# First transfers and zero products moved into the first projection's stage; right-hand output weights gated by GpSimd

### Which function is being tuned?

```python
# start: first block, layer 0
h = rms_norm(x, ln1_gain[l])
proj = h @ w_in[l]
...
# end: second block, layer_cd, and the final norm
y_d = neighborhood_attn(q, k, v, ck, cv, rpb)
y = jnp.concatenate([y_c, y_d], axis=-1) * jax.nn.silu(z)
x = x + gate * (y @ w_out)
...
return rms_norm_2(x, final_norm_g)
```

### What was edited?

Four things change. The block with the first transfers goes: SyncE issues them at the head of the first projection's stage, GpSimd fills its constants there, VectorE clears a 128x128 piece of another buffer (`causal`) for the products of zeros, and there are nine such products in place of five. In the last attention's stage GpSimd multiplies the two ring buffers with the right-hand weights by the gate, 128x2048 each. In the last stage VectorE therefore adds the right-hand products to x without a multiplication by the gate. The output is stored in four halves, the left ones by SyncE and the right ones by ScalarE, where there were two whole tiles by SyncE.

```diff
@@ on_scalar, on_tensor (norm_programs) @@
-                    nc.scalar.copy(rstd[:, ROW_RSTD:ROW_RSTD + 1], minus_half[:, 0:1])
+                    act.wait_ge(zeros_here, 1)
+                    nc.scalar.copy(rstd[:, ROW_RSTD:ROW_RSTD + 1], zeros[:, 0:1])
...
-                    for _ in range(5):
+                    for _ in range(9):
                         nc.tensor.matmul(banks[:, 0, 0:P], zeros, zeros, start=True, stop=True)
@@ project_features, gpsimd @@
+                    pool.wait_ge(gates_here, 32)
+                    for half in (2, 3):
+                        i = first[next_key[key]] + half
+                        half_here(pool, i)
+                        here = ring[:, i % SLOTS, :].rearrange("p (k n) -> p k n", n=BANK)
+                        nc.gpsimd.tensor_tensor(here, here, gate_rows[:, 0, right].unsqueeze(1).broadcast_to(
+                            [P, KC // 2, BANK]), ALU.mult).then_inc(weights_gated, 1)
+                    pool.wait_ge(weights_gated, 2)
@@ first block @@
-                with nc.Block() as block:
-                    @block.sync
-                    def _(sp):
-                        sp.dma_start(ident[:], dram["ident"]).then_inc(ident_here, 16)
-                        for t in range(TT):
-                            sp.dma_start(x[:, t, :], dram["x"][:, t, :]).then_inc(x_tile_here[t], 16)
-                        sp.dma_start(feats[:], dram["feats"]).then_inc(feats_here, 16)
-
-                    @block.gpsimd
-                    def _(pool):
-                        nc.gpsimd.memset(flat[:], 0.0).then_inc(zeros_here, 1)
-                        nc.gpsimd.memset(minus_half[:], -0.5)
-                        nc.gpsimd.memset(kcT[:], 0.0)
-                        nc.gpsimd.memset(rpb_rows[:], 0.0)
-                        nc.gpsimd.memset(cond_pad, 0.0).then_inc(padded, 1)
+                def fill(pool):
+                    nc.gpsimd.memset(minus_half[:], -0.5).then_inc(padded, 1)
+                    nc.gpsimd.memset(cond_pad, 0.0).then_inc(padded, 1)
+                    nc.gpsimd.memset(flat[:], 0.0).then_inc(padded, 1)
+                    nc.gpsimd.memset(kcT[:], 0.0).then_inc(padded, 1)
+                    nc.gpsimd.memset(rpb_rows[:], 0.0).then_inc(padded, 1)
+                    pool.wait_ge(padded, 5)

                 def load_rest(sp):
+                    sp.dma_start(ident[:], dram["ident"]).then_inc(ident_here, 16)
+                    for t in range(TT):
+                        sp.dma_start(x[:, t, :], dram["x"][:, t, :]).then_inc(x_tile_here[t], 16)
+                    sp.dma_start(feats[:], dram["feats"]).then_inc(feats_here, 16)
                     for q in range(2):
                         load_first_part(sp, q)
...
-                    sp.wait_ge(padded, 1)
+                    sp.wait_ge(padded, 2)
@@ project_and_prepare @@
                 def _(pool):
+                    if first_load:
+                        fill(pool)
...
                 def _(dve):
+                    if first_load:
+                        nc.vector.memset(zeros, 0.0).then_inc(zeros_here, 1)
@@ project_and_norm @@
                     for t in tiles:
                         sp.wait_ge(left_normed, t + 1)
-                        sp.wait_ge(right_normed, t + 1)
-                        sp.dma_start(out[0, t * P:(t + 1) * P, :], finished[:, t, :]).then_inc(stored, 16)
-                    sp.wait_ge(stored, 16 * TT)
+                        sp.dma_start(out[0, t * P:(t + 1) * P, 0:BANK], finished[:, t, 0:BANK]).then_inc(stored, 16)
+                    sp.wait_ge(stored, 16 * 2 * TT)
...
+                    for t in tiles:
+                        act.wait_ge(right_normed, t + 1)
+                        act.dma_start(out[0, t * P:(t + 1) * P, BANK:2 * BANK], finished[:, t, BANK:2 * BANK]
+                                      ).then_inc(stored, 16)
...
-                        nc.vector.tensor_tensor(mixed[:, t, cols], banks[:, 4 * s + t, :], gate[:, cols],
-                                                ALU.mult).then_inc(gated, 1)
-                        dve.wait_ge(gated, n)
-                        nc.vector.tensor_tensor(x[:, t, cols], mixed[:, t, cols], x[:, t, cols],
-                                                ALU.add).then_inc(added, 1)
+                        product = banks[:, 4 * s + t, :]
+                        if s == 0:
+                            nc.vector.tensor_tensor(mixed[:, t, cols], product, gate[:, cols], ALU.mult).then_inc(gated, 1)
+                            dve.wait_ge(gated, n)
+                            product = mixed[:, t, cols]
+                        nc.vector.tensor_tensor(x[:, t, cols], product, x[:, t, cols], ALU.add).then_inc(added, 1)
```

More of the change, by code:

```diff
@@ L924, in project_features @@
                        "gate_turned", "gate_biased", "ctx_added", "channels_copied", "tokens_ready", "tokens_copied", "product_ready",
-                       "bias_masked", "fourier_gated", "fourier_high", *TURNED_SIGNALS, *CTX_ROW_SIGNALS, *CTX_SIGNALS,
+                       "bias_masked", "fourier_gated", "fourier_high", "weights_gated", *TURNED_SIGNALS, *CTX_ROW_SIGNALS, *CTX_SIGNALS,
                        *NORM_SIGNALS) as (
@@ L928, in project_features @@
                     gate_turned, gate_biased, ctx_added, channels_copied, tokens_ready, tokens_copied, product_ready,
-                    bias_masked, fourier_gated, fourier_high, *signals), nc.Block() as block:
+                    bias_masked, fourier_gated, fourier_high, weights_gated, *signals), nc.Block() as block:
                 own_signals, signals = signals[0:len(TURNED_SIGNALS)], signals[len(TURNED_SIGNALS):]
@@ L1938, in first_block @@
                                                 gn_gain, branch, find_angles, (ang, quarter), ((0, 1), [ln1]),
-                                                None if layer else load_rest,
-                                                flat[:].rearrange("p a l g -> p (a l g)")[:, 0:P])
+                                                None if layer else load_rest, None if layer else fill, causal[:, 0:P])
                         mixers(layer, sb2, proj, qn, kvn, pos_of)
@@ L1980, in project_and_prepare @@
         def project_and_prepare(layer, hidden, widths, proj, four, cosT, sinT, gn_gain, branch, find_angles,
-                                angles, norm_of, load_rest, zeros):
+                                angles, norm_of, load_rest, fill, zeros):
             key, n_slabs = ("w_in", layer), len(widths)
```

### What did one profiled run look like?

The page is one execution under the profiler, slowest core; times in us unless marked ns, Lnnn a source line. Parts: engine busy times, 40 slices in busy tenths (PEclk is TensorE's granted clock), DMA queues, the critical chain, the costliest instruction groups (busy, mean ns, idle before and its releaser), DMA issues. The chain is left out here.

```text
span 1076.1 us, 17324 instructions
## 1 busy us (share of the span) xinstructions
PE 1051.7 (98%) x6788; PEld 900.5 (84%) x6788; DVE 751.0 (70%) x1442; ACT 549.1 (51%) x993; POOL 63.4 (6%) x80
## 2 busy tenths in 40 slices
PE   8999999999999999999999999999999999999996
PEld 7877889899988886888998899888886687989865
DVE  5766757655556576777788888789898945824765
ACT  5543845544445454764444544452657833623563
POOL 1000000000000000001000000020051301000000
PEclk9999999999999999999999999999999999999998
DMA  9758056565564657325856566593326233943200
GB/s 344 263 197 344 3 157 195 162 201 191 192 196 163 196 196 266 120 84 185 185 196 196 160 199 197 189 305 133 110 93 260 78 118 107 257 140 118 60 21 40
DMA packets 55477, 183.33 MB, mean 170 GB/s; under 512 B 21092, under 2 KB 33764, under 8 KB 35940
## 3 DMA queue, kind: packets, MB, share of 16 engines
q1 hardware_dynamic: 55396, 182.22, 51.8%
HBM read 179.31 MB, written 2.90 MB: 169 GB/s over the span
## 5 line engine op out<-in xcount | busy, mean ns | idle before, releaser
L257 DVE TENSOR_TENSOR w_lo<-ring,w_hi 128x1024 fp32r<-128x1024 f32 x259 | 316.2, 1223 | 179.8 <-ACT w_hi L242 176.2
L242 ACT CAST w_hi<-ring 128x1024 fp32r<-128x1024 f32 x259 | 270.9, 1054 | 318.0 <-PE banks L313 317.5
L313 PE MATMUL banks<-f_hi,w_hi 128*128 128x256 f32 x512 | 144.0, 281 | 0.0
L313 PE MATMUL banks<-f_hi,w_lo 128*128 128x256 f32 x512 | 143.8, 281 | 0.0
L313 PE MATMUL banks<-f_lo,w_hi 128*128 128x256 f32 x512 | 143.8, 281 | 0.0
L313 PE MATMUL banks<-w_hi,u_hi 128*128 128x512 f32 x256 | 100.1, 391 | 0.0
L313 PE MATMUL banks<-w_hi,u_lo 128*128 128x512 f32 x256 | 99.9, 390 | 0.0
L313 PE MATMUL banks<-w_lo,u_hi 128*128 128x512 f32 x256 | 99.9, 390 | 0.0
L313 PEld LDWEIGHTS banks<-f_hi,w_hi 128*128 128x128 f32 x512 | 96.4, 188 | 0.7 <-DVE f_lo L444 0.2
L313 PEld LDWEIGHTS banks<-f_lo,w_hi 128*128 128x128 f32 x512 | 96.5, 188 | 0.5
L313 PEld LDWEIGHTS banks<-f_hi,w_lo 128*128 128x128 f32 x512 | 96.5, 188 | 0.0
(11 more groups left out here) (421 smaller groups left out, 2167.9 us busy)
## 6 DMA issues: line engine op xcount, KB each, us to landing
ring<-in_w_up SPq DMA_DIRECT2D x32, 1024.0 KB, 5.2
ring<-in_w_down SPq DMA_DIRECT2D x32, 1024.0 KB, 5.1
ring<-in_w_in SPq DMA_DIRECT2D x23, 1024.0 KB, 5.2
ring<-in_ab_ada SPq DMA_DIRECT2D x12, 1024.0 KB, 5.9
ring<-in_cd_ada SPq DMA_DIRECT2D x12, 1024.0 KB, 5.2
ring<-in_cd_in SPq DMA_DIRECT2D x12, 1024.0 KB, 5.6
ring<-in_w_out SPq DMA_DIRECT2D x8, 1024.0 KB, 7.5
ring<-in_ab_in SPq DMA_DIRECT2D x16, 512.0 KB, 4.8
```

What stands on the lines that cost most here:

```text
L242: nc.scalar.copy(w_hi[:, n % PARTS, :], part_source(key, q)).then_inc(hi_ready, 1)
L257: nc.vector.tensor_tensor(w_lo[:, n % PARTS, :], part_source(key, q), w_hi[:, n % PARTS, :].bitcast(F32), ALU.subtract).then_inc(part_read ...
L313: mm = nc.tensor.matmul(dst, a, b, start=first_one and i == 0, stop=last_one and i == 2, skip_group_check=shares_bank)
```

### How fast was the old version?

| what | value |
|---|---|
| median of 3 runs | 1077.88 us (1077.81 to 1078.22) |
| span of the profiled execution | 1076.1 us |
| PE busy | 1051.7 us (98%) |
| DVE busy | 751.0 us (70%) |
| ACT busy | 549.1 us (51%) |
| POOL busy | 63.4 us (6%) |
| HBM traffic | 169 GB/s over the span |

### What was expected?

TensorE was taken to bound nearly the whole kernel, so only the two ends and the stretch with GpSimd's new work could move the time. Sum: 1077.88 - 1.3 - 0.6 + 0.1 = 1076.1 us, range 1075.2 to 1077.0 us.

### What happened to the run time?

The edit hardly moved the run time (+0.36%).

The changed kernel takes 1081.95 us (median of 5 runs, 1081.02 to 1082.29), the kernel before 1077.88 us (5 runs, 1077.75 to 1078.22). The ratio is 1.0036, 95% interval 1.0024 to 1.0048: 4.07 us slower. The profiled executions differ by the same amount, spans of 1080.2 and 1076.1 us, so the traces can account for it.

A forecast was written before the change was run, and what follows sets the result against it.

The forecast's parts named there:

- the third term: Last attention: disturbance of VectorE, busy 8.85 of 10 us there, by GpSimd's gating, allowed 0.1 us.
- I allow 0.1 us of disturbance: Last attention: allowance for GpSimd's gating, said to fit there though VectorE is busy 8.85 of 10 us.
- GpSimd's time: Last attention: about 5.1 us per gating, 10.2 us for both, scaled from 1272 ns for a 128x512 sum.
- The way named to a slower time: Last attention: GpSimd's reads stretch VectorE by a third in 10 us, costing 3.3 us; 1079.3 us; chance of slower 0.05.
- The end: Last stage: without gate multiplications the last normalisation ends about 1.37 us earlier; kernel end 1.0 to 1.8 earlier, 1.3 likely.
- The start: Kernel start: weights asked for some 0.4 us earlier, TensorE's transposes up to 0.8 us earlier; 0.6 us gain taken.
- The two ends together: Kernel start and last stage: gains of 0.6 us and 1.3 us, both subtracted from 1077.88 us.

### Why was the prediction wrong?

The prediction had three terms: 1.3 us gained at the end, 0.6 us gained at the start, and 0.1 us allowed for disturbance of VectorE by GpSimd's new work; its sum was 1076.1 us. The measured 1081.95 us fails on the third term: VectorE lost 6.20 us where 0.1 was allowed. The other two are off by some tenths.

The main cause: GpSimd's two multiplications of 128x2048 took 4.80 and 5.47 us, and two VectorE operations whose tensors all lie in SBUF got done only behind the end of the running one. In the changed kernel's trace VectorE's forming of the low part of the weights took 3.42 us for 1.22 and a normalisation of attention weights 3.57 us for 0.48. VectorE is what the attention waits for, so 6.20 us were lost there, of which 1.80 us fell in the stretch in which TensorE, after 3.75 us of standing still, ran at a granted clock of 0.50 to 0.71 (0.50 is 1.2 GHz, 1.00 is 2.4). That the gating is the cause is shown by taking it out, with VectorE's multiplication put back and the rest kept (1077.64 us), and that the length of the operation is what hurts by cutting the same work into 16 operations of 128x256 (1076.44 us).

- The step that failed was "I allow 0.1 us of disturbance", a term for which no reason was given. GpSimd's time came out as estimated (10.2 us, measured 10.24), in part by luck, as some of the 10.24 is GpSimd's own waiting: gated alone, the first buffer took 4.54 us. VectorE's 8.85 us of work in 10 was read too, but the two were not put together: a wait of up to 5 us for an engine with a slack of about one. The way named to a slower time had the right pair of engines, at 3.3 us and a chance of 0.05; it took the effect for a stretching of VectorE by a third, while it is a wait for the end of the operation, and it left out what TensorE's clock adds.
- The end was right: 1.42 us from the two multiplications, against 1.37 reckoned. Storing in four halves from two engines gave nothing on top: 3.68 us from the last normalisation to the end, 3.62 before. ScalarE's two stores, issued one after the other over 1.06 us, took the place of one larger one.
- The start, reckoned at 0.6 us, gave less as far as these runs tell: ScalarE and VectorE first use the transposed x 0.32 us earlier, and TensorE's products are 0.30 us ahead at 30 us. The 0.73 us by which the trace is ahead before the last attention include 0.4 us that came up later, in stages that the change leaves alone, so they are not shown to be the start's. With the gating taken out and VectorE's multiplication put back, the new start and the new stores took 1077.64 us beside 1077.90, a difference within the noise. The gain also came another way: the products of zeros no longer held back the transposes, x itself did (0.55 us of waiting for its transfer), but each transpose was shorter, a median of 273 ns for 421, which fits with TensorE having been at work since 1.04 us in place of 2.96.
- The two ends together are worth about the 1.9 us that were forecast: with the gating in short pieces the kernel took 1076.44 us, 1.46 us less than the 1077.9 us beside it, and with the 0.59 us that its trace loses in the attention that makes an estimate of 2.05 us. With pieces of that length the net gain is 0.14%.

### What carries over to other kernels?

Work given to GpSimd is not free because GpSimd is idle: look at what VectorE does in the same stretch, and count each VectorE operation with all tensors in SBUF that can meet a long GpSimd one as a wait for up to its whole length (only those one column wide were not held up here). Cut such GpSimd work into operations about as short as VectorE's own (0.72 us here); sixteen short ones cost more GpSimd time than two long ones (12.88 us for 10.24) and held VectorE up for a tenth of the time (0.59 us for 6.20). In the profile such a wait does not show as idle time but as a single long operation, so compare the longest with the median of a group, above all where a mean has gone up.

### What did the runs show of the hardware?

- The wait between VectorE and GpSimd goes both ways: a GpSimd piece of 0.72 us took 1.71 us behind a VectorE operation, and VectorE operations took up to 4.11 us for 0.49 behind GpSimd's. With GpSimd's operations of 128x2048 the low part of the weights ended 1.08 and 1.09 us behind the end of the GpSimd operation in two traces, the normalisation 0.28, 0.28 and 0.30 us behind it in three. Operations with a PSUM source (0.40, 0.49 and 1.22 us) and the one-column reciprocal (0.16 us) were not held up.
- A gap of 3.75 us on TensorE was followed by a granted clock of 0.50 (1.2 GHz) for some 4 us; four transposes took 1.12 us there, 421 ns each but the first. At the start of the kernel the same 421 ns appear while the profile's granted clock reads 1.00, so the duration of a known product tells more there than that column. In the run with short pieces, at a clock of 1.00, four took 0.66 us (that operation's row in its timeline: "1019.78 0.66 PE L771").
- Which operation is hit, and so the time, moves with the arrival of a transfer of 512 KB: with GpSimd beginning at 1010.36 or 1010.92 us its first operation held up a normalisation, and with a beginning at 1011.43, 0.06 us behind the start of that normalisation, the low part of the weights.
